# Norm sums over added squares, modulation folded behind a transpose, decay rows on four row tiles, first weights in halves

## The diff under test

Squares: VectorE adds the squares of all four pairs of tiles into one pair, and the norm sum is two matmuls instead of eight. Modulation: the group mt holds four transposes into a whole bank, ScalarE copies two of every 32 columns of each quarter, and VectorE adds the four quarters; the third part of the first layer's modulation is taken ahead of the cross-attention's residual. ScalarE takes the row mr00 ahead of the wait for the head norm. Decay rows: the 16 rows are turned into four groups of partitions (0, 32, 64, 96), each group holds a quarter of the block diagonal, and the four matmuls read different partitions. The first weights come as two halves of 256 columns, one ahead of the memory's load.

```diff
@@ -48,7 +49,7 @@
 NORMS = ["ss1", "ss2", "ss3", "ss4", "ss5", "0ss", "1ss"]
-SQ_BASE = {name: 4 * n for n, name in enumerate(NORMS)}
+SQ_BASE = {name: n for n, name in enumerate(NORMS)}
 H_BASE = {name: 8 * n for n, name in enumerate(NORMS)}
@@ -277,7 +278,7 @@
         rs = sb("rs", [P, 2, S])
-        modr = sb("modr", [P, 2, 48])
+        modr = sb("modr", [P, 192])
         mod = sb("mod", [P, 2, 24, 2])
@@ -337,7 +338,8 @@
         h0 = H[:, 0].rearrange("p k s -> p (k s)")
-        bd = h0[0:16, :].rearrange("p (u s) -> p u s", u=16)
+        bd = h0[:, 0:512].rearrange("p (u s) -> p u s", u=4)
+        apr = view(13400, 128)
         kw = h0[:, 0:1024].rearrange("p (d h s) -> p d h s", d=2, h=4)
@@ -540,8 +544,10 @@
+            sp.dma_start(slot("in0")[:, :, 0:W2], rows(w_in, 0, W2)).then_inc(ld_first, 16)
             sp.dma_start(memin, t["mem"][0].rearrange("(t p) n -> p t n", p=P)).then_inc(ld_mem, 16)
-            load(*before[0])
+            sp.dma_start(slot("in0")[:, :, W2:512], rows(w_in, W2, W2)).then_inc(w_loaded[0], 16)
+            occupant[0] = "qk1"
@@ -650,10 +656,9 @@
                 b = group(name)
-                for k in range(KT):
-                    if k % 2 == 0:
-                        pe.wait_ge(sq_ready, SQ_BASE[name] + k // 2 + 1)
-                    mm(b[:, 0:S], ones, sq[:, k], k == 0, k == KT - 1)
+                pe.wait_ge(sq_ready, SQ_BASE[name] + 1)
+                for k in range(2):
+                    mm(b[:, 0:S], ones, sq[:, k], k == 0, k == 1)
                 filled()
@@ -692,8 +697,10 @@
             turn_tokens("mem", memin)
+            pe.wait_ge(ld_first, 16)
+            to_channels(["qk0"], slot("in0"), h, "ss1")
             weights(pe, "in0")
-            to_channels(["qk0", "qk1"], slot("in0"), h, "ss1")
+            to_channels(["qk1"], slot("in0")[:, :, W2:512], h)
             norm_sum("ss2", msq)
@@ -703,10 +710,10 @@
             to_channels(["qk2", "qk3"], slot("in1"), h)
-            pe.wait_ge(csq_ready, 4)
+            pe.wait_ge(csq_ready, 1)
             b = group("css")
-            for k in range(KT):
-                mm(b[:, 0:S], ones, msq[:, k], k == 0, k == KT - 1)
+            for k in range(2):
+                mm(b[:, 0:S], ones, msq[:, k], k == 0, k == 1)
             filled()
@@ -739,7 +746,7 @@
             b = group("apT")
-            turn(b[0:16, 0:P], sm[:, 112:128])
+            turn(b[:, 0:P], apr)
             filled()
@@ -752,8 +759,8 @@
                 b = group(f"A{j}")
-                mm(b[:, :], ones[0:16, :], bd[:, 4 * j:4 * j + 4, :])
-                filled()
+                mm(b[:, :], ones[32 * j:32 * j + 16, :], bd[32 * j:32 * j + 16])
+            filled("A0", "A1", "A2", "A3")
             memory_values(1)
@@ -762,7 +769,7 @@
                     for m in range(4):
-                        mm(b[:, 2 * m:2 * m + 2], mrow[:, c % 2, m * P:m * P + P], fold)
+                        turn(b[:, m * P:m * P + P], mrow[:, c % 2, m * P:m * P + P])
                     filled()
@@ -1239,10 +1246,9 @@
                     b = group("c1ss")
-                    for k in range(KT):
-                        if k % 2 == 0:
-                            pe.wait_ge(c1_sq, k // 2 + 1)
-                        mm(b[:, 0:S], ones, H[:, 1, k], k == 0, k == KT - 1)
+                    pe.wait_ge(c1_sq, 1)
+                    for k in range(2):
+                        mm(b[:, 0:S], ones, H[:, 1, k], k == 0, k == 1)
                     filled()
@@ -1473,15 +1479,18 @@
             take_values(0)
-            def take_modulation(L, c0, c1):
-                for name in modulation_groups(L, c0, c1):
+            def take_modulation(L, c0, c1, skip=0):
+                for name in modulation_groups(L, c0, c1)[skip:]:
                     c = int(name[3])
                     else:
-                        take(name, modr[:, L, 8 * c:8 * c + 8], lambda b: b[:, 0:8])
+                        if (L, c) == (1, 0):
+                            act.wait_ge(mod_read, 1)
+                        take(name, modr[:, 32 * c:32 * c + 32].rearrange("p (m r q) -> p m r q", m=4, r=2),
+                             lambda b: b[:, :].rearrange("p (m q r) -> p m r q", m=4, q=4)[:, :, 0:2, :])
@@ -1495,10 +1504,11 @@
                 take(f"WT{j}", flat(WT[:, 4 * j:4 * j + 4, :]))
+            take("mr00", mrow[:, 0, :])
             act.wait_ge(hss_ready, 1)
                 .then_inc(hsd_ready, 1)
-            take_modulation(0, 0, 4)
+            take_modulation(0, 0, 4, 1)
@@ -1779,9 +1789,13 @@
-            def squares(src, dst):
-
-                tt_(dst, src, src, ALU.mult).then_inc(sq_ready, 1)
+            def squares(src, sq, g, ready=sq_ready):
+
+                pair_ = slice(2 * g, 2 * g + 2)
+                link(tt_(sq[:, pair_], src[:, pair_], src[:, pair_], ALU.mult))
+                if g:
+                    ins = tt_(sq[:, 0:2], sq[:, 0:2], sq[:, pair_], ALU.add)
+                    link(ins) if g < 3 else ins.then_inc(ready, 1)
@@ -1794,7 +1808,10 @@
                 o = V_BMOD + NV1 + 24 * L
-                link(tt_(mod[:, L, m0:m1], modr[:, L, 2 * m0:2 * m1].rearrange("p (m r) -> p m r", r=2),
+                ins = dve.tensor_reduce(mod[:, L, m0:m1], modr[:, 8 * m0:8 * m1].rearrange("p (m r q) -> p m r q",
+                                                                                           r=2, q=4), AX.X, ALU.add)
+                link(ins) if not (L == 0 and m0) else tail(ins, mod_read)
+                link(tt_(mod[:, L, m0:m1], mod[:, L, m0:m1],
                          over(vT[:, o + m0:o + m1], [P, m1 - m0, 2], 2), ALU.add))
@@ -1817,20 +1834,19 @@
                 emptied(dve, f"x{g}")
-                squares(X[:, 0, 2 * g:2 * g + 2], H[:, 0, 2 * g:2 * g + 2])
+                squares(X[:, 0], H[:, 0], g)
             b = full(dve, "vec1")
                 emptied(dve, f"mem{g}")
-                squares(H[:, 1, 2 * g:2 * g + 2], msq[:, 2 * g:2 * g + 2])
+                squares(H[:, 1], msq, g)
             norm("ss2", H[:, 1], H[:, 1], lambda k: v1(V_GMEM, k))
                 emptied(dve, f"ctx{g}")
-                tt_(msq[:, 2 * g:2 * g + 2], X[:, 1, 2 * g:2 * g + 2], X[:, 1, 2 * g:2 * g + 2],
-                    ALU.mult).then_inc(csq_ready, 1)
+                squares(X[:, 1], msq, g, csq_ready)
             emptied(dve, "qk3")
@@ -1868,14 +1885,15 @@
             apc = sm[:, 112:128]
-            tail(tt_(u16(112), g5[:, :, :, 0, :], u16(900), ALU.subtract), ap_ready)
+            link(tt_(u16(112), g5[:, :, :, 0, :], u16(900), ALU.subtract))
+            tail(dve.tensor_copy(apr.rearrange("p (j c) -> p j c", j=4)[:, :, 0:16], over(apc, [P, 4, 16], 1)),
+                 ap_ready)
             b = full(dve, "apT")
-            taken(dve.tensor_copy(sm[0:16, 500:628], b[0:16, 0:P]))
+            taken(dve.tensor_copy(sm[:, 500:628], b[:, 0:P]))
             link(dve.tensor_reduce(sm[0:16, 128:129], sm[0:16, 500:628], AX.X, ALU.max))
             full(dve, "gu1")
-            link(tt_(bd, over(sm[0:16, 500:628], [16, 16, P], 1), over(ident[0:16, 0:16], [16, 16, P], 2),
-                     ALU.mult))
+            link(tt_(bd, over(sm[:, 500:628], [P, 4, P], 1), over(c1[:, SPR0:SPR0 + 4], [P, 4, P], 2), ALU.mult))
             tail(ts_(sm[0:16, 129:145], ident[0:16, 0:16], sm[0:16, 128:129]), dmx_ready)
@@ -1974,7 +1992,7 @@
                     taken(tt_(v, v, b[:, :], ALU.add))
-                    squares(X[:, 0, 2 * g:2 * g + 2], sq[:, 2 * g:2 * g + 2])
+                    squares(X[:, 0], sq, g)
@@ -2003,6 +2021,7 @@
             softmax([f"S{g}" for g in range(4)], 2, pm, 256, 0, (288, 296), X_SCALE)
+            modulation(0, 16, 24)
             residual("xw")
@@ -2076,8 +2095,6 @@
             tail(dve.memset(xs[:, :, A:AP_], 0.0), P_ready)
-
-            modulation(0, 16, 24)
@@ -2184,8 +2201,7 @@
                 cx_taken(ins)
-                tt_(H[:, 1, 2 * i:2 * i + 2], X[:, 1, 2 * i:2 * i + 2], X[:, 1, 2 * i:2 * i + 2],
-                    ALU.mult).then_inc(c1_sq, 1)
+                squares(X[:, 1], H[:, 1], i, c1_sq)
@@ -2240,7 +2256,7 @@
             for g in range(4):
-                squares(X[:, 0, 2 * g:2 * g + 2], sqx[:, 2 * g:2 * g + 2])
+                squares(X[:, 0], sqx, g)
             context_residual(3)
@@ -2343,7 +2359,7 @@
                     if L == 0:
-                        squares(X[:, 0, 2 * j:2 * j + 2], H[:, 0, 2 * j:2 * j + 2])
+                        squares(X[:, 0], H[:, 0], j)
@@ -2356,7 +2372,8 @@
     one[:, IO0:SEL0] = np.arange(A)[None, :]
-    one[:, SEL0:] = i % 32 == np.arange(2)[None, :]
+    one[:, SEL0:SPR0] = i % 32 == np.arange(2)[None, :]
+    one[:, SPR0:] = i % 32 == i // 32 * 4 + np.arange(4)[None, :]
```

More of the change, by code:

```diff
@@ L38 @@
 SEL0 = IO0 + A
-CONST1 = SEL0 + 2
+SPR0 = SEL0 + 2
+CONST1 = SPR0 + 4
 DFT0, CD0, POOL0, ROPE0 = 0, 1024, 1280, 1280 + 2048
@@ L405, in first_and_second_block @@
```

(3 more changed lines are left out.)

## What the kernel has to compute

```python
def rms_norm(x, g):
    xf = x.astype(jnp.float32)
    y = xf * lax.rsqrt(jnp.mean(xf * xf, axis=-1, keepdims=True) + RMS_EPS)
    return (y * g.astype(jnp.float32)).astype(x.dtype)

# first block
x = x + parallel_mixer(rms_norm(x, g_mix[l]), w_in[l], ...)
x = x + memory_cross_attention(rms_norm(x, g_xattn[l]), rms_norm(mem, g_mem[l]), ...)
x = x + hier_moe(rms_norm(x, g_moe[l]).reshape(Bq * S, D), ...)
...
# inside the mixer: decay weights of the mLSTM, a row per head and chunk
Dm = jnp.where(mask, b[..., :, None] - b[..., None, :] + ig[..., None, :], -jnp.inf)
Wqk = jnp.exp(Dm - m_t[..., None]) * jnp.einsum('bhctd,bhcsd->bhcts', q, k)
...
# a layer of the second block: six chunks of 512 columns of w_mod, two rows (c and c_ctx)
shift, scale, gate = jnp.split(jax.nn.silu(c) @ w_mod + b_mod, 3, axis=-1)
shift_c, scale_c, gate_c = jnp.split(jax.nn.silu(c_ctx) @ w_mod + b_mod, 3, axis=-1)
h = _rmsnorm(x, norm_g) * (1.0 + scale[:, None]) + shift[:, None]
hc = _rmsnorm(xc, norm_g) * (1.0 + scale_c) + shift_c
```

## Where the time went without the edit

| what | value |
|---|---|
| time, median of 3 runs | 1215.9 us (1214.12 to 1218.39) |
| profiled execution, its own time | 1215.09 us |
| its span | 1213.3 us |
| TensorE busy | 1157.2 us (95%) |
| VectorE busy | 307.1 us (25%) |
| ScalarE busy | 207.5 us (17%) |
| chain that ended last | TensorE 92%, DMA 3%, issue 2%, VectorE 2%, ScalarE 1% |
| HBM read | 319.89 MB, 265 GB/s over the span |

### Profiler output for the unedited kernel

How to read it: one execution, slowest core, us unless ns; L and a number is a source line. 1 busy time by engine, 2 the same in 40 slices (tenths; PEclk the granted TensorE clock), 3 DMA queues, 4 the chain that set the end, 5 groups by cost and what they waited for, 6 DMA issues and landing times.

```text
span 1213.3 us, 12805 instructions
## 1 busy us (share of the span) xinstructions
PE 1157.2 (95%) x5391; PEld 739.1 (61%) x5391; DVE 307.1 (25%) x685; ACT 207.5 (17%) x399; POOL 18.4 (2%) x38
## 2 busy tenths in 40 slices
PE   6999999999999998998999998999989999999998
PEld 5854847888865444443444444444448687878877
DVE  4330146242142211111111111121115614233231
ACT  2111322004022211131211011100011113101230
POOL 4100000000000000000000000000000000000000
PEclk9989999999979999999999998999999999999999
DMA  9954434764275899999999999999984253313300
GB/s 310 237 191 139 149 129 172 277 232 152 83 298 209 340 419 420 419 427 426 418 428 421 424 425 415 419 420 420 418 316 154 70 206 139 105 70 137 139 1 35
DMA packets 83692, 321.80 MB, mean 265 GB/s; under 512 B 6494, under 2 KB 26018, under 8 KB 70962
## 3 DMA queue, kind: packets, MB, share of 16 engines
q1 hardware_dynamic: 82096, 318.73, 67.1%
q0 software_dynamic: 1232, 1.46, 0.9%
q10 hardware_dynamic: 306, 0.77, 0.2%
HBM read 319.89 MB, written 1.05 MB: 265 GB/s over the span
## 4 chain that ended last, share of the span: by engine, by line
PE 92%; DMA 3%; issue 2%; DVE 2%; ACT 1%; SPq 0%; ACTq 0%; DVEq 0%
PE bank L628 86%; PE bank L631 5%; DMA ring<-in_w_in_dram 2%; DMA cw<-in_w_in_dram 1%; DVE ar L1764 0%; DVE rs L1788 0%; DVE ar L1772 0%; ACT ar L1515 0%; DVE sm L1995 0%; DVE H L1772 0%; ACT ar L1412 0%; DVE X L1772 0%; DVE rs L2248 0%; ACT sd L1412 0%; ACT L1515 0%
## 5 line engine op out<-in xcount | busy, mean ns | idle before, releaser
L628 PE MATMUL bank<-ring,ar 128*64 128x512 f32 (+1 forms) x1584 | 356.6, 598 | 26.4 <-issue 26.3
L628 PEld LDWEIGHTS bank<-ring,ar 128*64 128x64 f32 x1584 | 122.4, 139 | 242.7 <-issue 239.2
L1412 ACT ACTIVATE ar<-bank 128x512 f32<-128x512 f32 x165 | 97.2, 610 | 646.8 <-PE bank L628 593.2
L628 PE MATMUL bank<-H,ring 128*128 128x256 f32 x832 | 184.7, 382 | 2.4 <-DMA ring<-in_w_in_dram 2.2
L628 PEld LDWEIGHTS bank<-H,ring 128*128 128x128 f32 x832 | 158.5, 191 | 30.0 <-issue 3.2
L628 PE MATMUL bank<-ring,H 128*128 128x512 f32 (+1 forms) x384 | 143.0, 532 | 0.2 <-DVE H L1768 0.2
L628 PE MATMUL bank<-ar,ring 128*128 128x256 f32 x528 | 115.4, 380 | 0.0
L628 PEld LDWEIGHTS bank<-ring,H 128*128 128x128 f32 x384 | 74.0, 194 | 65.5 <-issue 61.2
L628 PEld LDWEIGHTS bank<-ar,ring 128*128 128x128 f32 x528 | 99.8, 190 | 14.1 <-issue 0.8
L2094 DVE COPY ar<-bank 128x512 f32 x32 | 22.2, 692 | 336.0 <-PE bank L631 336.0
L628 PE MATMUL bank<-H,cw 128*128 128x256 f32 x352 | 84.8, 386 | 4.9 <-DMA cw<-in_w_in_dram 4.9
(11 more groups left out here) (227 smaller groups left out, 628.8 us busy)
## 6 DMA issues: line engine op xcount, KB each, us to landing
ring<-in_w_gate_dram SPq DMA_DIRECT2D x32, 2048.0 KB, 17.0
ring<-in_w_up_dram SPq DMA_DIRECT2D x32, 2048.0 KB, 16.2
ring<-in_w_down_dram SPq DMA_DIRECT2D x32, 2048.0 KB, 12.4
ring<-in_w_in_dram SPq DMA_DIRECT2D x16, 2048.0 KB, 15.3
ring<-in_w_mod_dram SPq DMA_DIRECT2D x12, 2048.0 KB, 7.9
ring<-in_w_out_dram SPq DMA_DIRECT2D x6, 2048.0 KB, 7.8
cw<-in_w_in_dram SPq DMA_DIRECT2D x12, 1024.0 KB, 14.0
ring<-in_w_kv_x_dram SPq DMA_DIRECT2D x4, 2048.0 KB, 8.2
```

Source lines behind the costliest of these rows:

```text
L628: last[0] = pe.matmul(o, lhsT, rhs, start=start, stop=stop)
L1412: act.activation(dst, src, func, **kw).then_inc(drains[ORDER[INDEX[name]][1]], 1)
```

## Measured

The edit saved 1.2% of the run time.

The changed kernel takes 1202.85 us (1199.37 to 1204.85, four runs) beside 1215.01 us of the kernel before on the same chip: ratio 0.9884, 95% interval [0.9855, 0.9913]. That is 12 us less by the two medians and some 14 by the ratio: clear of the noise, and a little over one per cent. The profiled execution took 1202.06 us, its span is 1200.3 us.

A forecast was written before the change was run, and what follows sets the result against it. TensorE, busy 95% of the span with 92% of the chain, was taken as the bound. Terms 5.4 + 1.6 + 2.9 + 4.0 + 2.8 + 1.4 - 0.25 - 1.35 = 16.5, taken as 16 us: 1200 us, range 1195 to 1207.

The forecast's parts named there:

- TensorE sets the pace: Nearly the whole kernel: TensorE is busy 95% of the span, so work taken from it counts where nothing else is late.
- The rival, that a DMA stream at 99% swallows this: Expert weights: if their stream does not start earlier, savings before it are lost, 1217 us; no separate chance given.
- The sums of the memory (ss2) and the context (css): Norm sums whose squares are ready long before: two matmuls, about 0.9 us, replace eight, 3.62 us; 2.7 us saved each.
- The sums ss3, ss4, ss5: Norm sums directly behind their last squares: one more VectorE operation of about 0.65 us intervenes; 0.5 us saved at each.
- 1ss: Second layer's norm sum, directly behind its last squares: 0.1 us saved despite one more VectorE operation.
- The sum 0ss: Before 0ss, squares of 2.50 us become nearly 5 with three adds, delaying the reciprocal: 1.35 us lost.
- First weights in halves: Kernel start: weights arrived at 21.0 us after 2.2 us of waiting; with a half first, the first norm ends last, 1.4 saved.
- The gate transpose: At the gate transpose: it waits 0.25 us longer, counted as a loss.
- Decay rows: Four decay matmuls on 16 rows, 3.97 us, take about 1.0 on four row tiles side by side; 2.9 us saved.
- Modulation: Turned chunks fall from 1.05 us to about 0.5: six in the second layer save 3, two in the first 1; 4.0 us.
- the early row: First modulation row ahead of the head norm: most of the 2.58 us wait goes, head norm ends last; 2.8 us saved.

## Looking back

### Why the prediction came out near, and which of its steps did not

I forecast 1200 us (1195 to 1207) and 16 us of gain. Measured were 1202.85 us beside 1215.01: 12 us less by these medians, some 14 by the ratio of 0.9884 [0.9855, 0.9913], 13.0 between the two profiled executions. The chance of 0.93 that I gave to faster fits a gain clear of the noise; it would not fit a gain of 2%, which my own 1200 us was not either.

**The main cause of the gain** is what the change does outside the norm sums: the modulation turned by transposes with its first row taken early, the decay rows on four row tiles, and the first weights in halves. With all sums as before but the rest of the change in place the kernel took 0.9857 [0.9819, 0.9895] of the time before, no slower than the whole change. The modulation with the first row alone gave 0.9940 [0.9919, 0.9962], decay rows and halves alone 0.9934 [0.9909, 0.9958]; their product is 0.9874. The added squares alone gave 0.9971 [0.9943, 0.9999], and on top of the rest nothing that can be measured. My sum had it otherwise: 10.85 us for these parts and 5.65 for the sums of squares.

Not all of that gain is TensorE work taken away. 0.9857 stands for some 17 us (13 to 22), more than the 10.85, and TensorE's clock moved with it. Averaged over an execution the granted clock was 0.986 to 0.990 in the four runs with all sums as before, 0.973 to 0.984 in 13 runs of the kernel before on the same chip, and 0.972 to 0.983 in all 18 runs that add all squares, the changed kernel's four among them. So the other parts came with a higher clock, and with the added squares it was gone again. Why they come with it is not shown.

**TensorE sets the pace: right.** Its groups ran 18.05 us ahead at the first expert. The rival, that a DMA stream at 99% swallows this, fell: the experts took 514.8 us before and 514.9 after, and the DMA engines' full stretch began a slice of the span earlier.

**The sums of the memory (ss2) and the context (css), 2.7 us saved each: right.** ss2 fell from 3.62 to 1.03 us with no wait; the mixer's v products behind both sums gained 5.18 us on the start of ss2.

**The sums ss3, ss4, ss5 (ahead of the cross-attention, ahead of the experts and behind them) and 1ss (second layer), 1.6 us saved together: wrong.** I let one more VectorE operation of about 0.65 us stand between the last squares and the sum. But behind the last products came three of them at 0.69 us each (residual, square, add) and the handing over between engines, and TensorE waited 2.39, 2.39, 2.40 and 2.58 us. With two matmuls behind it that is about the 3.6 us of the old sum again: before, the first six matmuls had run while VectorE squared the last tiles. Behind ss4 and ss5 nothing was won, behind 1ss 0.24 us were lost. Behind ss3 0.85 us were lost, since the next group, four modulation quarters, took 3.24 us, not 1.92, with a granted clock of 0.58 behind the wait. That is not a fixed price: with the first loads as before but all else changed, the same wait was followed by 1.92 us.

**The sum 0ss (first layer of the second block), 1.35 us lost: right in kind, but it was 4.74 us.** The squares and adds took 5.05 us in a chain where the squares alone had taken 2.50, and the layer's first products began 2.60 us later against the residual's, not 1.35. And those products took 16.11 us, not 13.97: that second term was missing from my sum. The granted clock was 0.56 from 921.0 to 927.6 us, between 2.4 GHz (1.00) and 1.2 GHz (0.50), mostly the lower. Windows of TensorE in the changed kernel (stretch, length, busy, granted clock, DMA, GB/s):

```profile
921.00:927.60 6.60, 4.09 (x8) 0.56 0.00 0
927.60:944.00 16.40, 16.34 (x34) 0.87 0.00 1
```

and with all sums as before:

```profile
915.00:922.40 7.40, 7.26 (x34) 1.00 0.00 0
922.40:936.30 13.90, 13.81 (x33) 1.00 0.01 1
```

The six matmuls more that each of the two sums had there (0ss and the context's c1ss) had kept TensorE busy while it would have waited. On that the Trainium skill ("TensorE: Matmul & The Clock Gate", "Why this matters for your kernels") says that idle gaps between bursts of matmuls bring back the half clock; the trace agrees here: it shows the wait of 3.97 us, then the granted clock of 0.56, and 2.14 us more for the products. Shorter waits are a risk more than a price: with only the decay rows and the first weights changed, TensorE waited 2.58 us for a modulation row and ran at full speed behind it.

**First weights in halves, 1.4 us saved: wrong in the full change.** I let the first norm end last, and put nothing for that norm's own added squares. What ended last was the memory, whose turning stands ahead of the first products: it came at 20.0 us, since half of the weights now stood before it in the same queue (18.2 us from issue to landing, 10.6 before). And its turning took 3.68 us, as the first transposes of the kernel do, not some 1.9. It stood behind a wait of 3.25 us for the added squares of the first norm (ss1); in the two other traces with that wait it took 3.05 and 3.20 us, in the five without it 1.91 to 1.97. The granted clock reads 1.00 in that stretch, so the rows do not show what slowed it. The first products began 2.45 us later than before. With ss1 as before the halves do not hurt: the products began at 20.85 us beside decay rows alone and at 20.13 in the changed kernel with all sums as before, for 21.01 in the kernel before, and they took 13.98 and 14.04 us, for 15.77. So it was ss1's adds and the halves together that failed. The Trainium skill ("DMA: Bandwidth & Descriptors", "Queues, rings and completion order") states that a DMA engine takes the descriptors of a ring in order; the memory's later landing agrees.

**The gate transpose 0.25 us later: right.** It waited 0.79 us for 0.56.

**Decay rows, 2.9 us saved: right.** 3.97 us became 1.33, and the memory values behind them gained 2.63 us on their start. The Trainium skill ("TensorE: Matmul & The Clock Gate", "Measured speedup vs the span model") gives 3.07 times for four row tiles of 32 rows and 512 columns; here it is 3.97 / 1.33 = 3.0. But the old rows ran at a granted clock of 0.92; in a trace where they ran at 1.00 they took 3.67 us, and 3.67 / 1.33 is 2.8. Not in my sum: the products behind took 14.00 us, not 15.36, as the granted clock there rose from 0.92 to 1.00.

**Modulation 4.0 us and the early row 2.8: right in total.** Alone they gave 7.3 us. Between the first modulation row and the mixer's output the gain was 4.71 us, where I had 3.3 (2.8 and one chunk of 0.5). But part of the old time was clock: where the same old code ran at full clock, it needed 14.61 us there and not 17.89, so at equal clock the new code's 12.80 to 13.18 us save 1.4 to 1.8. The head norm then ends last, as forecast (1.69 us).

So the total came near because misses cancelled, and that was luck. Some 8.5 us were lost that I had not counted: 3.4 around 0ss, 2.8 at the four sums ss3 to 1ss, and 2.3 at the start (0.95 us behind at ss2 instead of 1.4 ahead). Against that, stretches at the lower clock in the trace before are shorter in the trace after, by some 6 us in three of them: 1.4 in the mixer's o, gv and gu products, 1.4 in the memory values, 3.3 in the old code between the first modulation row and the mixer's output. That these 6 us come from the change is not shown.

### What to carry to other kernels

Work moved from the engine that sets the pace to an idle one pays where its operands are ready long before (3.62 us became 1.03 at ss2). Where the pacing engine already waits for them, the moved work lengthens the wait, and matmuls that ran in the shadow of that wait were free (3.62 us became 2.39 of waiting and two matmuls at ss3). Count a new TensorE wait twice: for its length and for what the groups behind it may take at the lower clock. When a load is put ahead of another, look at which of the two the engine's own order needs first.

### What I had not expected of the hardware

In two of the three traces that have the four decay matmuls on 16 rows, one after another, the clock was lower in them and behind them, with no wait right ahead of them: the products of the memory values behind them took 15.36 and 16.51 us (granted clock 0.92 and 0.85), and 14.00 in the third (1.00). Behind the four row tiles they took 14.00 us in all five traces. That the old form lowers the clock is not shown by so few traces. Likewise 48 identical products of the mixer (o, gv, gu) took 43.64 us before (granted clock 0.95), 42.26 after (0.98) and 41.37 (1.00) to 43.06 in the experiments, though no run changed them: differences of one or two microseconds between two single traces can be the clock alone.
